# Turning the inputs of a decoder layer before launch, and running its first projection feature by feature

**Profile.** One profiled execution on the slowest core, in us unless ns is written; L12 is line 12 of the kernel. 1 busy time (PEld: TensorE's weight loads), 2 busy tenths in 40 slices (PEclk: granted clock), 3 DMA queues, 4 the chain that ended last, 5 costly groups with the idle time before them and its releaser, 6 DMA issues.

```text
span 1083.6 us, 14554 instructions
## 1 busy us (share of the span) xinstructions
PE 1059.2 (98%) x5924; PEld 501.3 (46%) x5924; DVE 273.1 (25%) x756; ACT 171.6 (16%) x305; POOL 18.2 (2%) x26
## 2 busy tenths in 40 slices
PE   9999999999999999999999999999999999999997
PEld 8884454444444444444444444444433434334366
DVE  7563721111111111111101111111111111111143
ACT  2550510000111111100011111111110111001034
POOL 0100200000000000000000000000000000000001
PEclk9999999999999999999999999999999999999998
DMA  9957689999999999999999999999999999999941
GB/s 284 352 221 293 272 328 426 432 417 434 425 430 429 431 430 435 428 432 431 432 426 432 428 428 428 430 431 433 434 431 429 429 431 433 429 425 428 427 188 40
DMA packets 34063, 425.89 MB, mean 393 GB/s; under 512 B 5366, under 2 KB 8654, under 8 KB 16236
## 3 DMA queue, kind: packets, MB, share of 16 engines
q1 hardware_dynamic: 34028, 425.37, 93.6%
HBM read 423.53 MB, written 1.43 MB: 392 GB/s over the span
## 4 chain that ended last, share of the span: by engine, by line
PE 77%; DMA 22%; DVE 0%; ACT 0%; SPq 0%; issue 0%; ACTq 0%
PE bank L1663 29%; DMA ring<-in_w 21%; PE bank L1700 17%; PE bank L1324 5%; PE bank L1578 5%; PE bank L1552 3%; PE bank L1774 3%; PE bank L1412 3%; PE bank L1600 2%; PE bank L1680 2%; PE bank L1563 2%; PE bank L1687 1%; DMA w_in<-in_w_in 1%; PE bank L1648 1%; PE bank L1505 1%; PE bank L1555 1%
## 5 line engine op out<-in xcount | busy, mean ns | idle before, releaser
L1663 PE MATMUL bank<-ring,xgT 128*64 128x512 f32 x2048 | 447.2, 593 | 13.0 <-DMA ring<-in_w 13.0
L1663 PEld LDWEIGHTS bank<-ring,xgT 128*64 128x64 f32 x2048 | 146.9, 137 | 295.1 <-issue 267.2
L1700 PE MATMUL bank<-ring,actT 128*64 128x512 f32 x1024 | 233.6, 598 | 0.4 <-ACT actT L720 0.4
L1700 PEld LDWEIGHTS bank<-ring,actT 128*64 128x64 f32 x1024 | 68.0, 136 | 115.0 <-issue 110.6
L1178 DVE TENSOR_SCALAR gmin<-bank 128x512 f32<-128x512 f32 x32 | 22.1, 692 | 337.1 <-PE bank L1663 337.1
L718 ACT ACTIVATE sig<-gmin 128x512 f32<-128x512 f32 x32 | 20.1, 629 | 433.1 <-DVE gmin L1178 433.1
L1110 DVE TENSOR_TENSOR xgT<-bank,vecT 128x512 f32<-128x512 f32 x32 | 22.1, 692 | 208.7 <-PE bank L1563 208.0
L1578 PE MATMUL bank<-wpickT,y 64*128 64x256 f32 x528 | 66.2, 389 | 0.5 <-ACT y L734 0.5
L1172 DVE TENSOR_SCALAR wpick<-slot_no,pos,share 128x128 f32<-128x128 f32 (+1 forms) x96 | 27.1, 338 | 146.6 <-PE bank L1663 146.6
L1578 PEld LDWEIGHTS bank<-wpickT,y 64*128 64x128 f32 x528 | 48.2, 186 | 31.0 <-issue 25.1
L731 ACT ACTIVATE y<-bank 128x512 f32<-128x512 f32 x31 | 18.5, 597 | 227.3 <-PE bank L1700 227.3
(11 more groups left out here) (307 smaller groups left out, 643.3 us busy)
## 6 DMA issues: line engine op xcount, KB each, us to landing
ring<-in_w SPq DMA_DIRECT2D x53, 4096.0 KB, 33.5
ring<-in_w SPq DMA_DIRECT2D x86, 2048.0 KB, 30.8
w_in<-in_w_in SPq DMA_DIRECT2D x3, 2048.0 KB, 12.3
w_out<-in_w_out SPq DMA_DIRECT2D x1, 4096.0 KB, 15.5
w_pg<-in_w_pg SPq DMA_DIRECT2D x4, 1024.0 KB, 27.1
h<-in_x_prompt SPq DMA_DIRECT2D x2, 512.0 KB, 3.9
w_in<-in_w_in SPq DMA_DIRECT2D x2, 512.0 KB, 7.4
w_in<-in_w_in SPq DMA_DIRECT2D x1, 1024.0 KB, 10.4
```

The source lines that it names most:

```text
L1663: ins = pe.matmul(bank[part][r, :], xgT[:, (k % FOUR) * W1_QUADS + k // FOUR, :], w[:, c:c + HALF], start=False, stop=(k == W1_SLOTS - 1), ...
L1700: ins = pe.matmul(bank[2][CAP * m:CAP * (m + 1), :], actT[:, half:half + CAP], pair[:, c:c + HALF], start=(f == 0), stop=(f == FF // P - 1 ...
```

**Starting point.**

| what the page shows | value |
|---|---|
| profiled execution, its span | 1085.3 us, 1083.6 us |
| PE (TensorE) busy | 1059.2 us, 98% |
| DVE (VectorE) busy | 273.1 us, 25% |
| ACT (ScalarE) busy | 171.6 us, 16% |
| HBM read | 423.53 MB, 392 GB/s over the span |
| chain that ended last | PE 77%, DMA 22% |
| idle of PE before the first experts' matmuls, all for DMA | 13.0 us |
| loads of the first group of w_in | two of 512 KB, one of 1024 KB |
| loads of x | two of 512 KB, one of 32 KB |

**Task.**

```python
n = rmsnorm(h, g_mix)
z = n @ w_in                                     # 1024 x 2048, four groups of 512 columns
u_a, v_a, x_b, g_b = split(z)
y_a, v_rows = gmlp_mixer(gelu(u_a), gelu(v_a), w_s, b_s, g_v)   # tril(w_s) over 128 positions
xc, buf = causal_conv(x_b, conv_bufs, conv_w, conv_b)           # width 4
hs, hT = rglru(xc, lru_states, w_a, b_a, w_x, b_x, lam)         # gates: sigmoid(xc @ w + b)
y = concatenate([group_rmsnorm(y_a), group_rmsnorm(hs * gelu(g_b))])
h = h + y @ w_out
h = h + moe(rmsnorm(h, g_ffn), w_r, b_r, w1, b1, w2, b2)        # top 4 of 32
h = h + sigmoid(rmsnorm(h, g_ple) @ w_pg + b_pg) * (p @ w_pp)
return rmsnorm(h, g_final), v_rows, buf, hT
```

**Patch.** x, p, the past state and all small vectors are laid out by features on the host before launch; `w_in`, `w_s`, `w_r` and `w_pp` are stored in the order in which the chip reads them. The transposes of them on TensorE go. The rows of x are still loaded too, for the residual and the root mean square, between the fourth and the fifth piece of the turned x. The new state leaves in one transfer and is turned on the host. The first group runs with the feature tile outside and the four column blocks inside, over banks 4 to 7, and x and `w_in` come in five pieces. The first gate runs behind block 6, the seventh block, and not behind block 5. The mask of `w_s` is applied to its transpose.

```diff
-    TURN_BANKS = ((0, 1, 2, 3, 4, 5, 6, 7), (5, 6, 7, 0, 1, 4, 2, 3))
-    SPARE = 384
+    TURN_BANKS = (5, 6, 7, 0, 1, 4, 2, 3)
     ACT_CHUNKS, DVE_CHUNKS = ((1, 3, 5, 7), (4, 5, 7)), ((0, 2, 4, 6), (0, 1, 2, 3, 6))
-    W_IN_CUTS = (0, 2, 4, KD)
+    X_CUTS = (0, 1, 2, 4, 6, KD)
     EMBED_BLOCK = 3
-    WARM_UP = (7, 1, 3)
+    WARM_UP = 7
...
-            load(vrows[0:KD, :], a["g_mix"][0].rearrange("(r j) -> r j", j=P), g_mix_in)
-            for t in range(2):
-                load(h[:, t, :], a["x_prompt"][0][t * P:(t + 1) * P, :], x_in[t])
-            load(h[0:NS, 2, :], a["x_sample"].rearrange("b s d -> (b s) d"), x_in[2])
-            for c in range(3):
-                load_w_in(0, W_IN_CUTS[c], W_IN_CUTS[c + 1], win_in[0][c])
-            for name, (r0, n) in VECTOR_ROWS.items():
-                src = a[name] if name == "g_final" else a[name][0]
-                if name == "g_mix":
-                    continue
-                if name in ("b_a", "b_x"):
-                    src = src.rearrange("(r q) j -> r (q j)", q=2)
-                elif name == "conv_w":
-                    src = src.rearrange("k (r j) -> (k r) j", j=P)
-                else:
-                    src = src.rearrange("(r j) -> r j", j=P)
-                load(vrows[r0:r0 + n, :], src, vec_in)
-            load(gain_rows, a["g_ffn"][0].rearrange("(j n) -> j n", n=FOUR * P), vec_in)
-            load(past[0:3 * NS, :], a["state_conv"][0].rearrange("b k d -> (b k) d"), past_in)
-            load(past[3 * NS:3 * NS + NS, :], a["state_lru"][0], past_in)
+                load(w_in[g][:, k0:k1, :], a["w_in"][c][:, k0:k1, :], s)
+
+            for c in range(len(X_CUTS) - 1):
+                k0, k1 = X_CUTS[c:c + 2]
+                if k1 == KD:
+                    load(h[:, 0:2, :], a["x_prompt"][0].rearrange("(t p) d -> p t d", p=P), x_in[0])
+                    load(h[0:NS, 2, :], a["x_sample"].rearrange("b s d -> (b s) d"), x_in[1])
+                load(nT[:, k0:k1, :], a["x_turned"][k0:k1].rearrange("k p t -> p k t"), xT_in[c])
+                if c == 0:
+                    load(vecT[:], a["vectors"], vec_in)
+                load_w_in(0, k0, k1, win_in[0][c])
+            load(pastT[:], a["past"], past_in)
             load_w_in(1, 0, KD, win_in[1][0])
...
-            load(ws[:], a["w_s"][0].rearrange("g t s -> t g s"), ws_in)
+            load(wsT[:], a["w_s"], ws_in)
...
-            sp.wait_ge(news_taken, 1)
-            lru0 = 3 + 3 * NS
-            load(out["conv_prompt"].rearrange("l b k d -> (l b k) d"), news_rows[0:3, :], stored)
-            load(out["conv_sample"].rearrange("l b k d -> (l b k) d"), news_rows[3:lru0, :], stored)
-            load(out["lru_prompt"].rearrange("l b d -> (l b) d"), news_rows[lru0:lru0 + 1, :], stored)
-            load(out["lru_sample"].rearrange("l b d -> (l b) d"), news_rows[lru0 + 1:lru0 + 1 + NS, :], stored)
-
-            load(p_rows[:, 0:2, :], a["p_prompt"][0, 0].rearrange("(t p) d -> p t d", p=P), p_in)
-            load(p_rows[0:NS, 2, :], a["p_sample"][0].rearrange("b s d -> (b s) d"), p_in)
+            load(pT[:], a["p_turned"], p_in)
             sp.wait_ge(z_made, 4 * NB)
             load_quad(0, 1, 0, 1)
             sp.wait_ge(news_ready, 1)
-            for k in range(PLE // P):
-                load(w_pp[:, :, k, :], a["w_pp"][0][k * P:(k + 1) * P, :].rearrange("p (b n) -> p b n", n=P), wpp_in)
+            load(out["state"], news[:], stored)
+            load(w_pp[:], a["w_pp"], wpp_in)
             sp.wait_ge(yass_made, 1)
+            sp.wait_ge(stored, 16 * 3)
...
+            def scale_x(chunks):
 
                 for k in chunks:
-                    act.wait_ge(rows_turned, stage * KD + k + 1)
+                    act.wait_ge(xT_in[x_piece(k)], 16)
...
+            act.wait_ge(vec_in, 16)
+            scale_x(ACT_CHUNKS[0][:3])
             for t, rows in (TILES[0], TILES[2]):
-                act.wait_ge(x_in[t], 16)
+                act.wait_ge(x_in[t // 2], 16)
                 square_rows(t, rows, junk0)
-            act.wait_ge(vecT_ready, 1)
-            take_nT(xT, 0, "g_mix", TURN_BANKS[0], ACT_CHUNKS[0][:1])
             act.wait_ge(square_mid, 1)
             root_means()
-            take_nT(xT, 0, "g_mix", TURN_BANKS[0], ACT_CHUNKS[0][1:])
+            scale_x(ACT_CHUNKS[0][3:])
             act.wait_ge(rstd_spread, 1)
-            act.activation(rstd_rows, bank[5][:, 0:T], ACT.Copy).then_inc(rstd_rows_ready, 1)
+            act.activation(rstd_rows, bank[0][:, 0:T], ACT.Copy).then_inc(rstd_rows_ready, 1)
...
-            act.wait_ge(turned, 4)
-            act.activation(wsT[:].rearrange("p g t -> p (g t)"), bank[7][:], ACT.Copy).then_inc(wsT_ready, 1)
...
+            dve.wait_ge(vec_in, 16)
+            scale_x(DVE_CHUNKS[0][0])
             dve.memset(vss[:], 1.0)
...
+            scale_x(DVE_CHUNKS[0][1])
+            link(dve.memset(pos[:], -1.0))
+            dve.wait_ge(zeroed, 6)
+            dve.wait_ge(past_in, 16)
+            sam = xpad[:, :, 3 + SEQ:].rearrange("p b (s k) -> p b s k", k=4)
+            for blk in range(NB):
+                link(dve.tensor_copy(sam[:, blk, :, 0:3],
+                                     pastT[:, blk, 0:3 * NS].rearrange("p (s k) -> p s k", k=3)))
+            scale_x(DVE_CHUNKS[0][2])
+            dve.memset(y[:], 0.0).then_inc(y_ready, 1)
...
+            dve.wait_ge(x_in[0], 16)
+            junk = rg[:].rearrange("p b t -> p (b t)")[:, 0:D]
+            dve.scalar_tensor_tensor(out=junk, in0=h[:, 1, :], scalar=1.0, in1=h[:, 1, :], op0=ALU.mult,
+                                     op1=ALU.mult, accum_out=sumsq[:, 1:2]).then_inc(square_mid, 1)
+            scale_x(DVE_CHUNKS[0][3])
+            dve.wait_ge(rms_ready, 1)
+            dve.reciprocal(rstd[:], rms[:]).then_inc(rstd_ready, 1)
             dve.wait_ge(rstd_rows_ready, 1)
             dve.wait_ge(nT_dve, len(DVE_CHUNKS[0]))
             dve.wait_ge(nT_act, len(ACT_CHUNKS[0]))
-            dve.tensor_tensor(nT[:], xT[:], rstd_rows.unsqueeze(1).to_broadcast([P, KD, T]), ALU.mult
-                              ).then_inc(nT_scaled, 1)
-
-            dve.wait_ge(turned, 3)
-            dve.tensor_copy(pastT[:].rearrange("p b r -> p (b r)"), bank[4][:, 0:NB * 32]).then_inc(pastT_ready, 1)
-            dve.wait_ge(pastT_ready, 1)
-            sam = xpad[:, :, 3 + SEQ:].rearrange("p b (s k) -> p b s k", k=4)
-            for blk in range(NB):
-                link(dve.tensor_copy(sam[:, blk, :, 0:3],
-                                     pastT[:, blk, 0:3 * NS].rearrange("p (s k) -> p s k", k=3)))
-
-            dve.memset(y[:], 0.0).then_inc(y_ready, 1)
-
-
-            L = [lamt[:, j, :] for j in range(8)]
-            dve.wait_ge(vecT_ready, 2)
-            lam = vecT[:, VECTOR_ROWS["lam"][0]:VECTOR_ROWS["lam"][0] + NB]
-            link(dve.tensor_scalar(L[0], lam, -1.0, None, ALU.mult))
-            link(dve.tensor_tensor(L[1], lam, L[0], ALU.max))
-            dve.tensor_scalar(L[0], L[0], 0.0, None, ALU.max).then_inc(lam_abs_ready, 1)
-            dve.wait_ge(zeroed, 6)
+            for half in range(2):
+                k = slice(half * KD // 2, (half + 1) * KD // 2)
+                dve.tensor_tensor(nT[:, k, :], xT[:, k, :], rstd_rows.unsqueeze(1).to_broadcast([P, KD // 2, T]),
+                                  ALU.mult).then_inc(nT_scaled, 1)
+
             for blk in range(NB):
                 dve.wait_ge(z_made, blk + 1)
-                dve.tensor_tensor(xpad[:, blk, 3:3 + SEQ], bank[blk][:, 0:SEQ], rstd_rows[:, 0:SEQ], ALU.mult)
-                dve.tensor_tensor(sam[:, blk, :, 3], bank[blk][:, SEQ:T], rstd_rows[:, SEQ:T], ALU.mult
+                dve.tensor_tensor(xpad[:, blk, 3:3 + SEQ], bank[4 + blk][:, 0:SEQ], rstd_rows[:, 0:SEQ], ALU.mult)
...
-            pe.wait_ge(g_mix_in, 16)
-            pe.transpose(bank[7][:, 0:KD], vrows[0:KD, :], ident[0:KD, 0:KD]).then_inc(turned, 1)
-            pe.wait_ge(x_in[0], 16)
-            for k in range(KD - 1):
-                turn(h, 0, k, (0,))
-                warm_up(WARM_UP[1])
-            warm_up(WARM_UP[2])
-            pe.wait_ge(x_in[1], 16)
-            pe.wait_ge(x_in[2], 16)
-            for k in range(KD):
-                if k == KD - 1:
-                    pe.wait_ge(vecT_ready, 1)
-                turn(h, 0, k, (1, 2) if k < KD - 1 else range(NT)).then_inc(rows_turned, 1)
...
-            def turn_vectors():
-                pe.wait_ge(vec_in, 16 * len(VECTOR_ROWS))
-                wait_nT(0, TURN_BANKS[0].index(6))
-                pe.transpose(bank[6][:, 0:N_VECTOR_ROWS], vrows[:], ident[0:N_VECTOR_ROWS, 0:N_VECTOR_ROWS])
-                gains = gain_rows.rearrange("j (r q) -> j r q", q=FOUR)
-                for q in range(FOUR):
-                    ins = pe.transpose(
-                        bank[6][:, N_VECTOR_ROWS:N_VECTOR_ROWS + KD].rearrange("p (q j) -> p q j", q=FOUR)[:, q, :],
-                        gains[:, :, q], ident[0:W1_QUADS, 0:W1_QUADS])
```

(151 more changed lines are left out.)

113 lines of the change are left out of this document (40 added, 73 removed).

**Predicted.** The prediction took TensorE to bound the mixer, with the experts passing an earlier start on. Gains of 7.1, 0.44 and 1.05 us (8.6), less about 0.8, were taken as 1085.7 - 7.7 = 1078.0 us, between 1075.0 and 1082.5.

**Outcome.** Slower: a run takes 0.67% more time than it did.

The changed kernel takes 1093.49 us (median of four runs, 1092.09 to 1094.15), the kernel before 1085.82 us: a ratio of 1.0067, with a 95% interval of 1.005 to 1.0085. The forecast was 1078.0 us. The profiled execution took 1092.09 us, its span is 1090.4 us.

The account below looks back on a forecast made before the run.

Parts of the forecast that it names:

- The first group ends near 21 us and the second starts at 22, 7.1 us earlier: Mixer: taken feature by feature, the first group ends near 21 us; the second starts at 22 us, 7.1 us earlier.
- The second copy of x delays the last piece: Mixer loads: x travels twice, 1.1 MB more ahead of the last piece, some 3 us at the first loads' rate.
- 0.8 us for a wait at the first gate, for one more block in front covers the rest: Mixer's first gate: about 0.8 us lost waiting for the convolution; one more block in front covers most of the wait.
- The turning of the state and of p, left out, gives 1.5 us: Mixer: turning the new state (0.44 us) and p (1.05 us) goes away.
- The experts pass an earlier start on: Experts: DMA runs full at 428 GB/s, but first refills wait for TensorE, so the stream starts earlier by the same amount.
- The other side named in the forecast: Experts: saturated stream alone sets the end; second copy of x adds 2.5 us, to 1088.2 us; chance of slower 0.04.

**Why the prediction was wrong.**

The main cause of the measured outcome, 7.7 us more, is two things that the forecast did not look at, each worth about 6 us: the order of VectorE's instructions holds up the first projection, and the shorter program moves TensorE's second loop over the experts to a place where its instructions are loaded again at every turn. With 40 dummy instructions put back on TensorE ahead of the experts, and nothing else, the changed kernel took 1087.5 us and not 1093.5. With VectorE's instructions in another order, and nothing else, it took 1087.1 us. With both it took 1081.0 us, 4.5 us under the kernel before. That is still less than the 7.7 us forecast: the second group of blocks then began at 23.3 us, 5.8 us earlier than before, and the experts 4.7 us earlier; what was lost between the two was followed only as far as is said below. (The forecast's own terms, 7.1 + 0.44 + 1.05 - 0.8, give 7.8 us of gain; it took 7.7. That slip is not what failed.)

**The first group ends near 21 us and the second starts at 22, 7.1 us earlier: the step that failed in the mixer.** The second group started at 29.3 us, 0.2 us later than before. The forecast asked when the transfers land and how long TensorE computes, and not in which order VectorE does what stands between them. The pieces of x and `w_in` came in time (TensorE waited 1.8 us for `w_in` in all, and ScalarE scaled the sixth feature tile at 10.8 us). But VectorE, which works in program order, stood at the wait for the past state until 17.0 us, a wait that the change had moved from behind the scaling of x to a place within it; the scaling of the fifth feature tile stood behind it and came at 18.0 us, and that of the seventh stood behind 3.7 us of constants as well and came at 24.2 us. With VectorE's order repaired and nothing else, the second group began at 23.0 us, where the forecast had 22.

**The second copy of x delays the last piece: small.** With both repairs TensorE waited 1.8 us for pieces of the first group and 0.5 us for the second group's weights. The second copy is still loaded there, so it was not what made the kernel slow; what it costs was not measured by itself.

**0.8 us for a wait at the first gate, for one more block in front covers the rest: right, nearly in size.** The wait was 1.3 us in the changed kernel and 1.0 us with both repairs. With the gate put back to its old place in the repaired kernel, TensorE waited 3.5 us there and the time rose from 1081.0 to 1085.8 us.

**The turning of the state and of p, left out, gives 1.5 us: given back in part.** The transposes are gone, but where those of p had stood, TensorE now waits 0.6 us for VectorE.

**The experts pass an earlier start on: right, with a condition that was missed, and the second step that failed.** TensorE's program works through the experts in steps of 27.57 us, in two loops, of which the second makes three passes of five steps. In six variants of the changed kernel in which this second loop was loaded once, the time followed the start of the experts to within 0.7 us, from 5.4 us earlier to 3.7 us later. That is the mechanism forecast. But the forecast had no term for a change within the experts' stretch. Its instructions are the same, and their place is not. In the changed kernel the program ahead of the second loop is shorter. At each of the loop's two turns back, TensorE stood for 2.9 and about 5 us without any wait that the profile names, and its clock fell to its lower level of 1.2 GHz and made the next 64 matmuls take 16.35 us for 13.74. Twelve loads of instructions ran between 700 and 900 us, none in the kernel before, and each of the four stops (the first begins at 697.8 us) has one load in it. Sixteen dummy instructions ahead of the loops ended it (1086.4 us), and 80 to 109 of them in the kernel before brought it about there.

What a turn costs can be followed in numbers. From one step's first expert matmul to the same point two steps on, 55.14 us pass in an undisturbed loop, and 65.98 us over the first turn of the changed kernel (670.67 to 736.65 us). That is 10.8 us more, and 9.8 us at the second. In the chain of the changed kernel:

```profile
670.67 13.74 PE bank L1581 x64
...
736.65 13.73 PE bank L1581 x64
```

The 20.6 us are not all paid: while TensorE stands, the weights run ahead, and the 13.0 us that it would have waited for them later fall away. The 7.6 us left are near the 6.2 by which the time exceeds the later start.

The limit itself is not shown by the trace, only its two sides. What the trace does show is the size of the loop in loads: in the kernel before, its first pass brings six loads of 16 KB between 560 and 680 us, one in each 20 us, and from 680 to 900 us, over the two turns back that follow, there is none. Counted by its matmuls and weight loads alone (582 and 580 between 740 and 840 us in the changed kernel), a turn of five steps has about 1600 instructions; waits and branches come on top.

The Trainium skill (Runtime: NRT & Kernel Launch, section Instruction fetch mechanics) says that TensorE holds 128 KiB of instructions, 2048 of them, filled in blocks of 16 KiB, 256 each, and that loading runs ahead in sequence. The trace agrees in the block's size: 46 loads make 0.75 MB, 16 KB each. As an estimate from that page's figures the 1600 instructions are 6.3 blocks, which touch seven blocks from most starting places and eight from some; eight are all that fit into 128 KiB, with none left for the block that is loaded ahead. That would explain why 16 instructions decide, but it is argued, not measured. The same section says that a taken branch whose target is not in "the current 2-page window" must first fetch that page. The trace does not bear out a window of two blocks: the kernel before turns this loop back twice between 690 and 900 us without a load.

That the stops are two or one by how many of the loop's instructions stand in its first block was tested at one place: the kernel before, with 109 more instructions ahead of the loop, so that by their count it begins at the same place in a block as in the changed kernel, stopped twice at each turn (3.9 and 4.9 us at the first) and lost 6.5 us over its start, as the changed kernel lost 6.2. With 80 dummy instructions it stopped once a turn and lost 2.9 us. Other places were not tried.

**The other side named in the forecast** (the experts' stream sets the end by itself and the second copy of x delays it, 1088.2 us) had the direction right, but not the cause. With that copy in place and both repairs the time is 1081.0 us.

**What to carry to other kernels.**

Where a change moves waits in a program, read the order of every engine that stands between the transfers and the bottleneck, not the bottleneck's alone: one early wait for a small, late transfer held up VectorE, and through it TensorE, for the whole gain. Where a program holds a long loop, a change in front of it can alter the loop without touching it: compare the instruction loads in the loop's later turns before and after, and look for idle time put down to "issue" where the loop turns back. When two causes are mixed, set the time against the start of the next stage; what is left over belongs to the other one.

**What the hardware showed beside that.**

- TensorE's clock reacted to dummy work that looked harmless. With 23 idle matmuls of 32 columns in place of two of 512 the clock fell to 0.50 and they took 8.18 us for 1.98. With 29 fulfilled waits ahead of 12 of 84 columns TensorE stood for 2.3 us, the clock fell to 0.50 too, and the experts began 10.1 us late. The same 12 of 84 columns without the waits kept the clock at 1.00.
- GpSimd's work beside it holds up VectorE. While GpSimd worked on the bias, a VectorE instruction of 8 columns with two inputs took 1.12 us, and 0.23 us when GpSimd was held. The Trainium skill (SBUF — State Buffer, section Who interferes with whom) says that a VectorE instruction with two inputs in SBUF, the memory on the chip that both work in, contends with a GpSimd instruction that reads SBUF; the trace agrees, 1.12 us against 0.23 us.
